# Where TensorE turns the picks of the second and third search tile among the ahead indices

## The edit

On TensorE the second tile's picks are turned behind ten of the twelve ahead indices instead of twelve, and the third tile's behind eleven and a half. ScalarE's copies and Gelus follow in that order, with the third tile's exponential behind the second tile's copies as before.

```diff
@@ ScalarE
             ahead_out(AHEAD_TOPK // 2)
             gate_exp(1)
-            for i in range(AHEAD_TOPK // 2 + 1, AHEAD_TOPK):
+            for i in range(AHEAD_TOPK // 2 + 1, AHEAD_TOPK - 2):
                 ahead_out(i)
             picks_out(1)
             gate_exp(2)
+            ahead_out(AHEAD_TOPK - 2)
             picks_out(2)
+            ahead_out(AHEAD_TOPK - 1)
@@ TensorE
             turn_picks(0)
-            for c in range(AHEAD_TOPK // 2 * KC, AHEAD_TOPK * KC):
+            for c in range(AHEAD_TOPK // 2 * KC, (AHEAD_TOPK - 2) * KC):
                 ahead(c)
             turn_picks(1)
+            for c in range((AHEAD_TOPK - 2) * KC, AHEAD_TOPK * KC - KC // 2):
+                ahead(c)
             turn_picks(2)
+            for c in range(AHEAD_TOPK * KC - KC // 2, AHEAD_TOPK * KC):
+                ahead(c)
             pe.wait_ge(picks_copied, 3 * 3)
```

## What the kernel has to compute

```python
def _peer(h, wq, keys, u_tab, v_tab):
    ...
        q = (tb @ wq).reshape(TOK_BLOCK, PEER_HEADS, 2, PEER_DK)
        s = jnp.einsum('thpd,hpkd->thpk', q, keys).astype(jnp.float32)
        sv, si = lax.top_k(s, PEER_TOPK)
        cand = (sv[:, :, 0, :, None] + sv[:, :, 1, None, :]).reshape(TOK_BLOCK, PEER_HEADS, PEER_TOPK * PEER_TOPK)
        fv, fi = lax.top_k(cand, PEER_TOPK)
        i1 = jnp.take_along_axis(si[:, :, 0], fi // PEER_TOPK, axis=-1)
        i2 = jnp.take_along_axis(si[:, :, 1], fi % PEER_TOPK, axis=-1)
        eid = (i1 * PEER_NKEYS + i2).reshape(TOK_BLOCK, PEER_HEADS * PEER_TOPK)
        g = jax.nn.softmax(fv, axis=-1).reshape(TOK_BLOCK, PEER_HEADS * PEER_TOPK)
        hid = jax.nn.gelu(jnp.einsum('td,ted->te', tb, u_tab[eid]).astype(jnp.float32), approximate=False)
        return jnp.einsum('te,ted->td', (g * hid).astype(tb.dtype), v_tab[eid])
```

## The kernel as it stood

| what | value |
|---|---|
| median of 3 runs | 2351.08 us (2346.46 to 2353.37) |
| the profiled execution, its time / span | 2345.72 us / 2343.9 us |
| TensorE matmul busy | 2235.7 us, 95% |
| VectorE / ScalarE / GpSimd busy | 70% / 40% / 16% |
| chain that ended last, on TensorE | 81% |
| granted TensorE clock, mean | 0.982 |
| load of 512 KB of `in_v`, median from issue to landing | 5.6 us |

### Its profile

One profiled execution on the slowest core, in us unless ns is written; L12 is line 12 of the kernel. 1 busy time (PEld: TensorE's weight loads), 2 busy tenths in 40 slices (PEclk: granted clock), 3 DMA queues, 4 the chain that ended last, 5 costly groups with the idle time before them and its releaser, 6 DMA issues.

```text
span 2343.9 us, 38297 instructions
## 1 busy us (share of the span) xinstructions
PE 2235.7 (95%) x14720; PEld 1941.2 (83%) x14720; DVE 1649.7 (70%) x2952; ACT 931.5 (40%) x1051; POOL 365.8 (16%) x316
## 2 busy tenths in 40 slices
PE   6899999779999989899999999999999999999997
PEld 2498888448879988789998888888888888888996
DVE  1269787435457779667887787777877777766786
ACT  1333232543353127544444344343443433444444
POOL 1043000300000019300111222122212222110000
PEclk9999999989999999999999999999999999999998
DMA  9977767958644444667778998988988889887663
GB/s 377 380 267 288 279 235 253 395 227 314 225 165 135 160 157 180 249 231 233 274 280 312 330 341 323 338 328 329 349 308 340 334 319 339 298 268 280 213 200 130
DMA packets 152113, 643.39 MB, mean 274 GB/s; under 512 B 16720, under 2 KB 17104, under 8 KB 133648
## 3 DMA queue, kind: packets, MB, share of 16 engines
q1 hardware_dynamic: 122112, 444.65, 53.8%
q0 software_dynamic: 28400, 187.90, 20.6%
q10 hardware_dynamic: 1440, 8.56, 0.9%
HBM read 618.05 MB, written 22.99 MB: 273 GB/s over the span
## 4 chain that ended last, share of the span: by engine, by line
PE 81%; DMA 7%; DVE 5%; POOL 2%; ACT 2%; issue 1%; SPq 0%; DVEq 0%; ACTq 0%
PE vb L1565 17%; PE zb L1550 15%; PE vb L1567 7%; PE zb L1552 7%; PE zb L518 5%; PE zb L520 5%; PE zb L519 5%; DMA ada_first<-in_w_ada 3%; PE vb L1594 3%; PE vb L1583 2%; PE vb L1210 2%; PE zb L1512 2%; POOL one L730 2%; DMA ada_in<-in_w_ada 1%; DMA raw<-in_v 1%
## 5 line engine op out<-in xcount | busy, mean ns | idle before, releaser
L462 ACT ACTIVATE hi<-raw 128x1024 fp32r<-128x1024 f32 x624 | 659.1, 1059 | 992.6 <-PE vb L1565 352.0
L471 DVE TENSOR_TENSOR lo<-raw,hi 128x1024 fp32r<-128x1024 f32 x624 | 763.6, 1228 | 291.9 <-ACT hi L462 284.4
L1550 PE MATMUL zb<-act_hl,hi 128*128 128x448 f32 x1792 | 577.1, 376 | 3.3 <-DVE lo L471 3.3
L1565 PE MATMUL vb<-w_rest,hi 128*128 128x448 f32 x1536 | 518.8, 377 | 0.0
L1552 PE MATMUL zb<-act_hl,lo 128*128 128x224 f32 x1680 | 444.6, 265 | 0.0
L1550 PEld LDWEIGHTS zb<-act_hl,hi 128*128 128x128 f32 x1792 | 334.9, 188 | 53.6 <-issue 24.6
L1567 PE MATMUL vb<-w_rest,lo 128*128 128x224 f32 x1280 | 341.3, 267 | 0.0
L1552 PEld LDWEIGHTS zb<-act_hl,lo 128*128 128x128 f32 x1680 | 321.0, 191 | 5.1
L1565 PEld LDWEIGHTS vb<-w_rest,hi 128*128 128x128 f32 x1536 | 290.6, 189 | 22.1
L518 PE MATMUL zb<-act_hl,hi 128*128 128x288 f32 x960 | 287.0, 299 | 0.0
L519 PE MATMUL zb<-act_hl,hi 128*128 128x288 f32 x960 | 282.6, 294 | 0.0
(11 more groups left out here) (281 smaller groups left out, 2716.7 us busy)
## 6 DMA issues: line engine op xcount, KB each, us to landing
raw<-in_v SPq DMA_DIRECT2D x256, 512.0 KB, 5.6
raw<-in_u SPq DMA_DIRECT2D x224, 512.0 KB, 5.1
raw<-in_w_in SPq DMA_DIRECT2D x80, 512.0 KB, 8.9
ada_first<-in_w_ada SPq DMA_DIRECT2D x64, 512.0 KB, 8.7
ada_mid<-in_w_ada SPq DMA_DIRECT2D x64, 512.0 KB, 5.2
ada_in<-in_w_ada SPq DMA_DIRECT2D x32, 512.0 KB, 10.3
raw<-in_w_out SPq DMA_DIRECT2D x32, 512.0 KB, 5.7
ada_last<-in_w_ada SPq DMA_DIRECT2D x32, 512.0 KB, 7.1
```

What stands on the lines that cost most here:

```text
L462: act.activation(hi[s][:, :], raw[s][:, :], ACT.Copy).then_inc(hi_ready, 1)
L471: dve.tensor_tensor(lo[s][:, :], raw[s][:, :], hi[s][:, :].bitcast(F32), ALU.subtract) \
L1550: last = pe.matmul(zb[:, bank, 0:2 * ND], w_h, act_hl[:, k, :, 0:ND], start=(k == 0), stop=(k == KC - 1))
L1565: last = pe.matmul(vb[:, bank, 0:2 * ND], v_h, w[:, e % 2, :, :], start=(e == 0), stop=(e == GI - 1))
```

## Expected

TensorE was taken as the limit to the end of the twelve ahead indices, then the chain hopping through the picks. Shift 7.3 plus clock 1.5 gave 8.8 us saved, so 2342.3 us, range 2337.5 to 2347.5.

## Timing with the edit

About level: a run takes 0.45% less time than it did.

The changed kernel takes 2337.97 us (median of 11 runs, 2334.62 to 2343.46) against 2350.65 us (11 runs of the kernel before, 2344.08 to 2353.37). The ratio is 0.9955, 95% interval 0.9945 to 0.9965, or 10.6 us of 2350.65 (8.2 to 12.9). The profiled execution took 2334.62 us with a span of 2332.8 us, 11.1 us less than the span before. The forecast was 2342.3 us, range 2337.5 to 2347.5.

A forecast was written before the change was run, and what follows sets the result against it.

The forecast's parts named there:

- a chain of hops: Behind the twelve ahead indices: TensorE turns the second tile's picks late, VectorE idles 9.58 us, then TensorE waits 4.52 us.
- The shift: Third tile's picks turned on TensorE at 857.0 instead of 864.32 us, so the gate groups begin 7.3 us earlier.
- The half index behind the third turn: On TensorE, 3.0 us of ahead matmuls run beside the copies and first one-hots, leaving a standstill under 2 us.
- The clock: First gate group at full clock 1.9 instead of 3.75 us, matmuls behind 0.8 us less; up to 2.7 us, 1.5 counted.
- The forecast's way to a slower kernel: Shifted gate stage makes two 512 KB value loads (5.6 us each) land behind others, 11 us, ending at 2353 us; slower 0.03.

## Review

### Why the prediction was right, and which term was too small

The main cause of the 10.6 us (ratio 0.9955, 0.9945 to 0.9965) is that the turn of the third tile's picks, for which everything behind it waits, comes 7.6 us earlier, so that the gate stage starts 7.8 us earlier. A smaller part is that the stage itself took 2.9 us less, 79.71 us instead of 82.65: 2.2 us of it because TensorE's clock no longer falls in the standstill ahead of it, and 0.7 us because a table load of ScalarE no longer falls inside it.

- **What bounded the stretch.** The prediction said that a chain of hops did: the second tile's picks, ready on VectorE at 845.86 us, were turned only at 858.98 us behind twelve ahead indices; VectorE's third tile waited 9.58 us for that turn, because all tiles share one buffer, and TensorE then waited 4.52 us for the third tile. Right. With the second turn alone moved, VectorE's wait and TensorE's 4.52 us were gone, the first gate group came 4.7 us earlier, and the kernel gained 7.0 us (4.5 to 9.6).

- **The shift, forecast as 7.3 us.** Right. Measured from the start of VectorE's last instruction for the second tile's picks, the third turn moved from 18.75 to 11.14 us (7.6 us) and the first gate group from 23.48 to 15.71 us (7.8 us). The prediction had the picks ready 1.1 us before ten indices end, and in the trace they end at 846.98 us and their turn starts at 847.99 us, 1.0 us later. That the time follows the moment of the third turn is shown by a run of its own: the full change with that turn put back by 6.8 us by unused matmuls ahead of it, and with VectorE as early and the clock as high as in the change, took 2345.46 us against 2338.39 us for the change on the same chip.

- **The half index behind the third turn.** The prediction laid 3.0 us of it beside the copies and one-hots. Its matmuls ran from 858.15 to 861.44 us, inside the 4.57 us from the third turn at 857.83 us to the first group at 862.40 us. The wait that was 4.18 us is 0.96 us.

- **The clock, taken as 1.5 us of a possible 2.7 us.** This is the term that was too small: it measured 2.2 us. Before, the granted clock was 0.50 (1.2 GHz) from 866 to 874 us and the first group took 3.75 us; after, it was 1.00 (2.4 GHz) and the group took 2.02 us. The Trainium skill ("TensorE: Matmul & The Clock Gate", "Part 1: The HAM clock gate (the "warmup" mystery)") says that the half-rate state is the default and that activity releases it; the trace agrees, with 0.50 up to 874 us and 0.95 from 874 to 878 us, once the groups were under way. The prediction had cut the term by nearly half, since GpSimd was as full as TensorE further on (18.49 against 18.55 of 20 us). That row stood for 880 to 900 us, and not for the first groups, where GpSimd waited for TensorE's slow group: 3.36 us idle ahead of its piece at 872.90 us and 1.77 us ahead of that at 876.29 us. After the change these waits were 1.63 and 0.64 us. Two pairs of kernels show the clock's part with the order held: filling both waits of the kernel before with matmuls whose result nobody uses left the third turn in its place and cut the stage from 82.65 to 80.41 us, and with only the second turn moved, filling the one wait left cut it from 81.18 to 79.86 us. In the times the first of these is within the noise (1.2 us, -0.9 to 3.3), so the clock's 2.2 us is shown by the traces and is only compatible with the times.

- **A term that the sum did not have.** The prediction added nothing to the shift and the clock. When ScalarE goes from the exponential to the Gelu, it loads a table for 1.28 us. Before, this stood at 892.29 us, inside the gate stage; after, at 851.03 us, ahead of it. With both waits of the kernel before filled, so that only the clock was mended, TensorE waited 1.26 us for ScalarE ahead of the eleventh group, against 0.57 us there in the full change, and the stage was 0.7 us longer (80.41 against 79.71 us).

- **What stood against it.** The forecast's way to a slower kernel was that two value loads would land 11 us late. The chain's first value load behind the stage took 9.96 us, against 10.25 us before, and from the last copy of the gate stage to the end of the span it was 1390.7 us, against 1392.2 us.

- **The sum.** 7.8 + 2.9 = 10.7 us at the end of the gate stage, against 8.8 forecast, and the timed 10.6 us agree. The measured median, 2337.97 us, lies just inside the low end of the range, 4.3 us below the forecast. Some 1.9 us of that are the clock term, the table load and the slightly larger shift (10.7 against 8.8), and the remaining 2.4 us are spread: the medians lie 12.7 us apart, where the ratio gives 10.6 us, and the forecast counted from 2351.08 us. With 0.5 us to the edge of the range, that the median stayed inside it is partly luck.

What stays open: with only the second turn moved and the wait that is left filled, the kernel timed as fast as the full change (ratio 0.9953, 0.9940 to 0.9966), though its first gate group comes 3.0 us later than in the change. Its six runs don't tell 3 us apart, but their gain of 11.0 us (8.0 to 14.1) is also above the 7.5 us that its trace shows at the end of the gate stage, and where the rest comes from is not shown. The kernel with only the third turn put back by 6.8 us speaks for the accounting by the third turn.

### What to carry to other kernels

Where several producers share one buffer and the consumer's engine works in order, look for the consumer's instruction that stands behind independent work: its start, against the end of what it needs, is the time to be had (here 858.98 against 845.86 us, or 13.1 us, of which 7.8 us reached the stage's start). Keep some of the independent work for the latency behind the last hand-over, which here left a wait of only 0.96 us and kept the clock up. When a shift is priced, read the follower's pace from the stretch that the shift touches, since a mean of the steady part hid that GpSimd was waiting for TensorE in the first groups. When a change moves work that needs another function table on ScalarE, see where the table load lands: here it left a stage in which TensorE waited for ScalarE.

### What the runs showed that was not expected

One wait of 4.18 us was enough for the granted clock to fall: with only the second turn moved, it was 1.00 up to 868 us, 0.58 from 868 to 870 and 0.57 from 870 to 872 us, and 1.00 again from 872 us, and the stage took 1.3 us more than with the wait filled. The wait of 0.96 us that the change leaves showed no fall.

The same VectorE instruction, the last of the second tile's picks, starts between 844.95 and 852.05 us in seven traces of kernels that are the same up to there. That spread of 7.1 us is as large as the shift to be explained, so the start of a stage says little, and its distance from an instruction ahead of the change says what the change did.
